# A streaming Conformer step on 8 cores: the convolution's LayerNorm inside the attention turns, and four smaller moves of order

## The chip, the cores and the metric

The kernel runs on the 8 cores of one Trainium2 chip (cores 0 to 3 are die 0, cores 4 to 7 die 1). Each core has five engines with queues of their own: TensorE (PE, matmuls and transposes, with its weight loads as PEld), VectorE (DVE), ScalarE (ACT), GpSimd (POOL) and SyncE (SP), which here only starts DMAs. GpSimd starts DMAs too. Engines wait for each other through semaphores, and each works through its own list in order. The metric is the device time in microseconds (us) of the slowest core.

## The reference

One layer of a hybrid encoder: one RMSNorm, one input projection, then chunked band attention (8 heads of 64) beside a convolution module (512 channels, depthwise, 31 taps), an output projection, and a SwiGLU block. 2048 prompt frames, and 32 sample frames with a cache of 512 keys.

```python
def trunk_layer(x, kv_past, conv_past, ...):
    z = rmsnorm(x, g_mix) @ w_in
    q, k, v, u = jnp.split(z, [ATTN_WIDTH, 2 * ATTN_WIDTH, 3 * ATTN_WIDTH], axis=-1)
    ...
    if kv_past is None:
        o_attn = band_attention_prompt(q, k, v, rel_table)
    else:
        o_attn, new_k, new_v = band_attention_sample(q, k, v, kv_past[0], kv_past[1], rel_table)
    o_conv, new_conv = conformer_conv(u, conv_past, w_dw, b_dw, ln_g, ln_b)
    x = x + jnp.concatenate([o_attn, o_conv], axis=-1) @ w_out
    h = rmsnorm(x, g_ffn)
    x = x + (jax.nn.silu(h @ w_gate) * (h @ w_up)) @ w_down

def conformer_conv(u_glu, conv_past, w_dw, b_dw, ln_g, ln_b):
    a, g = jnp.split(u_glu, 2, axis=-1)
    u = a * jax.nn.sigmoid(g)
    ...
    y = jax.nn.silu(layernorm(y, ln_g, ln_b))
```

Everything is float32. All products keep near-float32 precision by splitting each operand into a high part, rounded to the type fp32r, and a low part, the rest: hi x hi, lo x hi and hi x lo are added up.

## The kernel before

**Tiling.** Each core owns 256 prompt frames and 4 sample frames (W = 260 columns) and computes the 512 frames of the halo again (NT = 800 columns in all). Channels lie on the 128 partitions. Weights come in 96 units of 128 x 1024 floats (512 KB), in five slots (unit n is in slot n % 5), and a slot is free when TensorE has done unit n - 5 (`unit_done`): units 0 to 7 for u (W_U), 8 to 11 for v (W_V), 12 to 19 for q and k (W_QK), 20 to 27 for the output projection (W_OUT), 28 to 71 for gate and up (W_GU), 72 to 95 for down.

**High and low parts.** Most units land as `w_raw` (SP's queue); ScalarE makes `w_hi` (`high`), and VectorE or GpSimd makes `w_lo = w_raw - w_hi` (`low`, `lows`). Units 10 to 24 but for 22 take another way, with two DMAs of GpSimd's queue: `load_high` lands `w_hi`, `negate` writes -w_hi into `w_lo` (ScalarE, or VectorE for units 23 and 24), and `add_raw` adds the raw unit to that by an accumulating DMA. GpSimd's list alternates: `load_high(n)`, then `add_raw(n - 1)`, so each waits for the one before it.

**Stages.** (1) u: eight units over 318 columns; `first_unit` is written by hand, as its inputs `a_hi`, `a_lo` are made while it runs. (2) v. (3) Runs and turns. A run is one product of a q or k unit with 256 to 288 columns, 16 in all (four for each pair of heads). A turn is the attention of one head for 128 frames: `score` (TensorE), `shift` (VectorE: add the bias, take the minimum), `exponential` (ScalarE), `normalize` (VectorE), `turn` (five transposes on TensorE), `copy_turned` (ScalarE). Every four turns `weigh` multiplies the shares with v. There are 17 turns; the 16th, number 15, is the sample's (`score_sample`, `weigh_sample`, `turn_sample`). In turns 0 to 10 (`THREE` = 11) run t + 5 goes ahead of score t + 1, and the convolution's taps are done by VectorE in between; three score buffers are used from turn 11 on. (4) Output projection: parts over the attention's channels first, then over the convolution's. (5) Gate and up, units 28 to 71; (6) down, 24 units; (7) the last norm and the output.

**LayerNorm of the convolution.** `ln_total` sums the channels in turn 7, TensorE takes the mean in turn 9 (`column_mean` into bank 7), VectorE centres four tiles (`ln_centre`), ScalarE squares them (`ln_square`), GpSimd adds the squares (`add_ln_squares`, three adds), TensorE takes their mean (`ln_var`), ScalarE makes the root with Ln and Exp (`ln_log`, `ln_root`), and VectorE multiplies.

**Second norm.** `column_mean` over the squares of x1 (`ffn_sum`) stands behind unit 30 (`i == 2`); ScalarE then takes the root, changes its table, and does silu of f = 0, and only then the high part of unit 32.

The order in which ScalarE works through turns 0 to 10 is:

```python
for t in range(THREE):
    if t + AHEAD < RUNS:
        pack_high(t + AHEAD)
    exponential(t + 1)
    copy_turned(t)
    if t >= 2 and pv_pair(t - 2) is not None:
        take_high(pv_pair(t - 2))
    if t in NEGATE_AT:
        negate(NEGATE_AT[t])
```

Of the kernel before, what the change touches and what calls it, by code (L numbers as in the profile page):

```python
# [20 lines left out]
ACT = mybir.ActivationFunctionType  # L21
# [81 lines left out]
RUN_TAPS, TURN_TAPS = 3, 3  # L103
LN_SUM, LN_MEAN = 7, 9
X_BANK = 5
LOG_EXP, SIGMOID, SILU = "natural_log_exp_and_others", "sigmoid_and_others", "silu_and_others"
W_S = DEC

NEGATE_AT = {0: W_QK + 6, 1: W_QK + 7, 4: W_OUT, 5: W_OUT + 1}
RAW = (W_OUT + 2,)  # L110
# [35 lines left out]
def build(nc, w_units, x_u, x_h, x_t, consts, band_bias, cache_kT, cache_v, s_bias, ck_part, cv_part,  # L146
          y_out, k_out, v_out, vs_out, u_out, us_out, ck_out, cv_out):
    ctx = ExitStack()
    with ctx:
# [325 lines left out]
        def _(pool):  # L475
# [41 lines left out]
            load_high(casts[0])  # L517
            for before, n in zip(casts, casts[1:]):
                load_high(n)
                add_raw(before)  # L520
# [9 lines left out]
            add_ln_squares(2, 3, 4, 0)  # L530
            add_ln_squares(0, 2, 4, 2)
            add_raw(casts[-1])
            lows(CAST_TO, UNITS)
# [7 lines left out]
        def _(pe):  # L541
# [53 lines left out]
            def first_unit():  # L595

                out = bank(0)[:, 0:NU]

                for k in range(KD):
                    if k == 0:  # L600
                        pe.wait_ge(w0_hi, 1)
                    elif k == KD // 2:
                        hi_wait(0)
                    pe.wait_ge(au_hi, k + 1)
                    pe.wait_ge(au_lo, k + 1)
                    wh = w_hi[:, 0, k * P:(k + 1) * P]
                    pe.matmul(out, wh, a_hi[:, k, C_U:NT], start=k == 0, stop=False)
                    pe.matmul(out, wh, a_lo[:, k, C_U:NT], start=False, stop=False)
                    if k == 1:
                        pe.wait_ge(x_squared, 2)  # L610
                        sums(1)
                lo_wait(0)
                for k in range(KD):
                    last = pe.matmul(out, w_lo[:, 0, k * P:(k + 1) * P], a_hi[:, k, C_U:NT], start=False,
                                     stop=k == KD - 1)
                last.then_inc(unit_done, 1)
# [169 lines left out]
            def column_mean(out, ones, src):  # L786
                return pe.matmul(out, ones[:, :], src, start=True, stop=True)
# [31 lines left out]
            for t in range(THREE):  # L819
                if t + AHEAD < RUNS:  # L820
                    run(t + AHEAD)
                if t == LN_MEAN:

                    pe.wait_ge(run_evac, RUNS - 2)
                    pe.wait_ge(ln_sum, 1)
                    column_mean(bank(7)[:, 0:W], ones_c, ssum[:, 0:W]).then_inc(ln_mean, 1)
                score(t + 1)
                if t and pv_pair(t - 1) is not None:

                    weigh(pv_pair(t - 1))  # L830
                turn(t)
# [5 lines left out]
            pe.wait_ge(out_lo, 2)  # L837
            fill(FILL)
            score(12)
# [10 lines left out]
            turn(14)  # L850
            pe.wait_ge(ln_added, 3)
            column_mean(bank(7)[:, 0:W], ones_c, ln_squares(0)).then_inc(ln_var, 1)
            turn(SAMPLE_TURN)
            turn(16)
            weigh_sample()
            weigh(3, (1, 2, 3))
            turn_sample()
            weigh(3, (4, 0, 5))
            for j in (0, 1, 3, 4, 2):
# [32 lines left out]
            for i in range(2):  # L892
                ffn_part(i, KD - 1, KD)
            for i in range(2, 2 * FF):
                f, up = divmod(i, 2)
                if i < KD:
                    pe.wait_ge(x1_done, i + 1)
                else:

                    pe.wait_ge(prod_done if up else gate_scaled, f - 3)  # L900
                if i == 7:
                    pe.wait_ge(ffn_root, 1)
                project(W_GU + i, bank(BANKS[i % 8])[:, 0:W], lambda k: f_hi[:, k, :], lambda k: f_lo[:, k, :],
                        range(KD)).then_inc(unit_done, 1)
                if i == 2:
                    pe.wait_ge(sq1_added, KD)
                    column_mean(bank(BANKS[7])[:, 0:W], ones_d, ssum[:, 0:W]).then_inc(ffn_sum, 1)

# [25 lines left out]
        def _(act):  # L934
# [188 lines left out]
# [6 lines that stand above are left out]
                    take_high(pv_pair(t - 2))  # L1129
                if t in NEGATE_AT:  # L1130
                    negate(NEGATE_AT[t])
                if t == 8:
                    highs(W_OUT + 2, W_OUT + 3)
                if t == LN_MEAN:
                    ln_square(0)
                    ln_square(1)
            for t in (11, 12):
                exponential(t + 1)
                copy_turned(t)
            exponential(14)  # L1140
            ln_square(2)
            ln_square(3)
            copy_turned(13)
            exponential(SAMPLE_TURN)
            take_high(2)
            copy_turned(14)
            exponential(16)
            act.wait_ge(ln_var, 1)
            act.activation(ssum[:, 0:W], bank(7)[:, 0:W], ACT.Ln, bias=LN_EPS).then_inc(ln_log, 1)
            act.wait_ge(ln_log, 1)  # L1150
            act.activation(ssum[:, 0:W], ssum[:, 0:W], ACT.Exp, scale=-0.5).then_inc(ln_root, 1)
            copy_turned(SAMPLE_TURN)
            copy_turned(16)
            act.preload_act_table_set(SILU)
            act.wait_ge(px_done, 1)
            act.activation(sx[:, :], bank(7)[:, 0:P], ACT.Copy).then_inc(px_copied, 1)
            act.wait_ge(px_turned, 1)
            for e in range(2):
                last = act.activation(oa_hi[half(e), 0:FT, OWN:W], sample_out(e), ACT.Copy)
            last.then_inc(ox_hi, 1)  # L1160

            def swish(k):
# [18 lines left out]
            for j in range(KD):  # L1181
# [5 lines left out]
                highs(*HIGHS_X1[j])  # L1187
            act.preload_act_table_set(LOG_EXP)
            act.wait_ge(ffn_sum, 1)
            act.activation(rstd[:, 0:W], bank(BANKS[7])[:, 0:W], ACT.Ln, bias=RMS_EPS).then_inc(ffn_log, 1)  # L1190
# [4 lines left out]
            for f in range(FF):  # L1195
                act.wait_ge(gate_scaled, f + 1)
                act.activation(tmp[:, f % 3, 0:W], tmp[:, f % 3, 0:W], ACT.Silu).then_inc(silu_done, 1)
                highs(W_GU + 2 * f + 4, W_GU + 2 * f + 5)
                act.wait_ge(prod_done, f + 1)
# [20 lines left out]
        def _(dve):  # L1220
# [250 lines left out]

            for t in range(THREE):
                if t + AHEAD < RUNS:
                    evacuate(t + AHEAD)
# [13 lines left out]
                if t == LN_SUM:  # L1488
                    ln_total()
                if t == LN_MEAN:  # L1490
                    ln_centre(0)
                    ln_centre(1)
                    lows(W_OUT + 2, W_OUT + 3)
            shift(12)
# [4 lines left out]
            normalize(13)  # L1499
            ln_centre(2)  # L1500
            ln_centre(3)
            shift(SAMPLE_TURN)
# [195 lines left out]
```

## Time and profile before

| | us |
|---|---|
| median of 3 runs | 398.3 (397.09 to 398.64) |
| the profiled execution, whole | 397.09 |
| its span, core 4 (slowest) | 395.2 |
| spans of the cores | 391.4 to 395.2 |
| busy on core 4: PE | 376.3 (95%) |
| DVE, ACT, POOL | 248.8 (63%), 225.0 (57%), 106.9 (27%) |
| HBM read, mean rate | 71.07 MB, 186 GB/s |

A span runs from a core's first to its last instruction; the profiled execution's time is 1.9 us longer than that of its slowest core. Busy times of PE come from matmuls whose ends overlap in the pipeline, so the distance from one start to the next is what a matmul costs, not its own duration.

### The profile page before, as it was taken

The numbers are of one execution on the slowest core, as the hardware profiler recorded it, in microseconds if no ns is written. First come the engines' busy times: TensorE is split into PE (matmuls) and PEld (weight loads), VectorE is DVE, ScalarE is ACT, GpSimd is POOL, SyncE is SP. The second block draws the span as 40 slices with busy tenths as digits, with TensorE's granted clock in tenths as the row PEclk, the third lists the DMA queues.
The fourth block names the chain that finished last, engine by engine and source line by source line (L and its number), as shares of the span: only waits on it lengthen the run. The fifth ranks groups of instructions, "written<-read, shape, count | busy, mean of one in ns | idle before, by whom it ended". The sixth has DMA issues, their size and how long they took to land.

```text
span 395.2 us, 7195 instructions; the slowest of 8 cores (391.4 to 395.2 us)
## 1 busy us (share of the span) xinstructions
PE 376.3 (95%) x2890; PEld 355.9 (90%) x2890; DVE 248.8 (63%) x477; ACT 225.0 (57%) x378; POOL 106.9 (27%) x78
## 2 busy tenths in 40 slices
PE   8899999999989997899999999999999999999992
PEld 7799877898878986589989999999999999999991
DVE  3869975998977969824939954454345453453522
ACT  3486297865765666754855555554555455454431
POOL 2001111122110011300006544433443443354422
PEclk9999999999999999999999999999999999999997
DMA  7998779984996759806744455655566666666612
GB/s 174 326 276 233 199 77 287 248 192 96 245 243 177 184 158 278 164 4 185 241 161 160 167 197 172 184 187 182 191 175 192 175 196 182 200 197 194 212 43 108
DMA packets 23512, 73.73 MB, mean 187 GB/s; under 512 B 3604, under 2 KB 4244, under 8 KB 23352
## 3 DMA queue, kind: packets, MB, share of 16 engines
q1 hardware_dynamic: 19160, 58.32, 49.6%
q0 software_dynamic: 4032, 14.68, 16.5%
q8 instruction: 23, 0.38, 0.4%
q10 hardware_dynamic: 288, 0.28, 0.2%
q14 instruction: 9, 0.07, 0.1%
HBM read 71.07 MB, written 2.45 MB: 186 GB/s over the span
## 4 chain that ended last, share of the span: by engine, by line
PE 65%; DMA 13%; DVE 10%; ACT 4%; issue 4%; POOL 2%; POOLq 0%; SPq 0%; DVEq 0%
DMA w_hi<-w_units 10%; PE s_psum L567 9%; PE s_psum L562 9%; PE s_psum L563 8%; PE a_psum L563 6%; PE a_psum L567 6%; PE a_psum L562 6%; DVE y L1281 4%; PE r_psum L562 3%; PE r_psum L563 3%; PE r_psum L567 3%; DVE y L1303 2%; PE o_psum L762 2%; PE o_psum L563 2%; PE o_psum L567 2%
## 5 line engine op out<-in xcount | busy, mean ns | idle before, releaser
L937 ACT ACTIVATE w_hi<-w_raw 128x1024 fp32r<-128x1024 f32 x81 | 85.6, 1058 | 54.0 <-DMA w_raw<-w_units 54.0
L490 POOL TENSOR_TENSOR w_lo<-w_raw,w_hi 128x1024 fp32r<-128x1024 f32 x32 | 78.4, 2450 | 137.2 <-ACT w_hi L937 137.2
L1234 DVE TENSOR_TENSOR w_lo<-w_raw,w_hi 128x1024 fp32r<-128x1024 f32 x50 | 61.7, 1235 | 30.4 <-ACT w_hi L937 30.4
L562 PE MATMUL s_psum<-f_hi,w_hi 128*128 128x260 f32 x168 | 41.4, 284 | 0.8 <-ACT w_hi L937 0.8
L563 PE MATMUL s_psum<-f_lo,w_hi 128*128 128x260 f32 x168 | 41.0, 282 | 0.0
L1281 DVE SCALAR_TENSOR_TENSOR y<-u,cst,y 128x256 f32<-128x256 f32 x80 | 33.8, 481 | 0.7
L509 POOL DMA_DIRECT2D w_lo<-w_units x14 | 12.7, 910 | 76.4 <-ACT w_lo L942 68.3
L562 PEld LDWEIGHTS s_psum<-f_hi,w_hi 128*128 128x128 f32 x168 | 31.6, 188 | 1.0 <-issue 1.0
L563 PEld LDWEIGHTS s_psum<-f_lo,w_hi 128*128 128x128 f32 x168 | 31.7, 188 | 0.0
L567 PE MATMUL s_psum<-f_hi,w_lo 128*128 128x260 f32 x168 | 23.6, 283 | 0.2 <-POOL w_lo L490 0.2
L501 POOL DMA_DIRECT2D w_hi<-w_units x14 | 10.6, 761 | 42.4 <-PE a_psum L567 36.9
L567 PEld LDWEIGHTS s_psum<-f_hi,w_lo 128*128 128x128 f32 x168 | 21.5, 188 | 0.5 <-POOL w_lo L490 0.5
L563 PE MATMUL s_psum<-p_lo,w_hi 128*128 128x260 f32 x88 | 21.6, 283 | 0.0
L562 PE MATMUL a_psum<-f_hi,w_hi 128*128 128x260 f32 x88 | 21.5, 282 | 0.0
L562 PE MATMUL s_psum<-p_hi,w_hi 128*128 128x260 f32 x88 | 21.5, 281 | 0.0
L563 PE MATMUL a_psum<-f_lo,w_hi 128*128 128x260 f32 x88 | 21.5, 282 | 0.0
L562 PE MATMUL a_psum<-a_hi,w_hi 128*128 128x256 f32 (+3 forms) x80 | 21.4, 297 | 0.0
L563 PE MATMUL a_psum<-a_lo,w_hi 128*128 128x256 f32 (+3 forms) x80 | 20.8, 291 | 0.0
L1200 ACT ACTIVATE p_hi<-tmp 128x260 fp32r<-128x260 f32 x22 | 9.3, 422 | 18.8 <-DVE tmp L1565 18.8
L942 ACT ACTIVATE w_lo<-w_hi 128x1024 fp32r<-128x1024 f32 x12 | 12.5, 1053 | 12.3 <-DMA w_hi<-w_units 12.3
L1080 ACT ACTIVATE kp<-kT 64x256 fp32r<-64x256 f32 x24 | 10.0, 415 | 14.3 <-DVE kT L1371 14.0
L1044 ACT ACTIVATE prods<-u,cst 128x256 f32<-128x256 f32 x40 | 16.5, 494 | 1.0 <-DVE y L1303 1.0
(335 smaller groups left out, 1066.7 us busy)
## 6 DMA issues: line engine op xcount, KB each, us to landing
w_raw<-w_units SPq DMA_DIRECT2D x81, 512.0 KB, 4.6
w_hi<-w_units POOLq DMA_DIRECT2D x14, 512.0 KB, 10.5
w_lo<-w_units POOLq DMA_DIRECT2D x14, 512.0 KB, 7.8
comb<-band_bias SPq DMA_DIRECT2D x14, 320.0 KB, 7.1
xh<-x_h SPq DMA_DIRECT2D x4, 482.0 KB, 8.4
xt_halo<-x_t SPq DMA_DIRECT2D x1, 1536.0 KB, 12.0
xu<-x_u SPq DMA_DIRECT2D x4, 318.0 KB, 7.3
cache<-cache_kT SPq DMA_DIRECT2D x1, 1024.0 KB, 8.7
```

The source lines that it names most:

```text
L490: pool.tensor_tensor(w_lo[:, n % SLOTS, :], w_raw[:, n % SLOTS, :], w_hi[:, n % SLOTS, :].bitcast(F32), ALU.subtract).then_inc(lo_done["po ...
L501: pool.dma_start(w_hi[:, n % SLOTS, :], w_units[n]).then_inc(hi_landed[n % SLOTS], 16)
L509: pool.dma_start(w_lo[:, n % SLOTS, :], w_units[n], accum_op=ALU.add).then_inc(lo_landed[n % SLOTS], 16)
L562: pe.matmul(out, wh, hi(k), start=start and k == kts[0], stop=False)
L563: pe.matmul(out, wh, lo(k), start=False, stop=False)
L567: last = pe.matmul(out, wl, hi(k), start=False, stop=stop and k == kts[-1])
L937: act.activation(w_hi[:, n % SLOTS, :], w_raw[:, n % SLOTS, :], ACT.Copy).then_inc(hi_done, 1)
L942: act.activation(w_lo[:, n % SLOTS, :], w_hi[:, n % SLOTS, :].bitcast(F32), ACT.Copy, scale=-1.0).then_inc(negated, 1)
L1044: last = act.activation(prods[:, g % 3, c, :], u[:, c, t:t + OWN], ACT.Copy, scale=cst[:, C_WDW + c * TAPS + t:C_WDW + c * TAPS + t + 1])
L1080: last = act.activation(kp[half(e), n % 2, e, c0:c1], kT[half(e), n % 2, c0:c1], ACT.Copy)
L1234: dve.tensor_tensor(w_lo[:, n % SLOTS, :], w_raw[:, n % SLOTS, :], w_hi[:, n % SLOTS, :].bitcast(F32), ALU.subtract).then_inc(lo_done["dve ...
L1281: dve.scalar_tensor_tensor(out=y[:, c, 0:OWN], in0=u[:, c, t:t + OWN], scalar=w, in1=y[:, c, 0:OWN], op0=ALU.mult, op1=ALU.add).then_inc(t ...
```

## The change

Five moves, and what goes with them; no arithmetic changes.

1. `first_unit`: the low-part matmuls of k = 0 to 5 go between k = 5 and k = 6 of the high part.
2. `NEGATE_AT`: ScalarE's negations of units 18 and 19 come in turns 1 and 2, not 0 and 1.
3. LayerNorm: the mean goes ahead of run 14 (turn 9), all four centrings and the low part of unit 22 ahead of VectorE's `evacuate(14)`, all four squares to the end of ScalarE's turn 8, the mean of squares to turn 10 behind run 15, Ln and Exp behind turn 10. On GpSimd's list the three adds go ahead of `load_high(24)` and `add_raw(23)`.
4. Last turns: on TensorE `weigh_sample` goes ahead of `turn(16)`, `weigh(3)` is in one piece behind `turn_sample`; on ScalarE `copy_turned(15)` goes ahead of `exponential(16)`, and the table of silu is loaded behind the sample's output. Two of the four fill matmuls (each two passes) ahead of score 12 go.
5. Second norm: `column_mean` goes ahead of unit 30, and the high part of unit 32 ahead of the root.

```diff
-NEGATE_AT = {0: W_QK + 6, 1: W_QK + 7, 4: W_OUT, 5: W_OUT + 1}
+NEGATE_AT = {1: W_QK + 6, 2: W_QK + 7, 4: W_OUT, 5: W_OUT + 1}
...
-            for before, n in zip(casts, casts[1:]):
+            for before, n in zip(casts, casts[1:-1]):
                 load_high(n)
                 add_raw(before)
...
             add_ln_squares(0, 1, 2, 0)
             add_ln_squares(2, 3, 4, 0)
             add_ln_squares(0, 2, 4, 2)
+            load_high(casts[-1])
+            add_raw(casts[-2])
             add_raw(casts[-1])
...
-                lo_wait(0)
-                for k in range(KD):
-                    last = pe.matmul(out, w_lo[:, 0, k * P:(k + 1) * P], a_hi[:, k, C_U:NT], start=False,
-                                     stop=k == KD - 1)
+                    elif k == 5:
+                        lo_wait(0)
+                        for m in range(6):
+                            pe.matmul(out, w_lo[:, 0, m * P:(m + 1) * P], a_hi[:, m, C_U:NT], start=False, stop=False)
+                for k in (6, 7):
+                    last = pe.matmul(out, w_lo[:, 0, k * P:(k + 1) * P], a_hi[:, k, C_U:NT], start=False, stop=k == 7)
...
             for t in range(THREE):
-                if t + AHEAD < RUNS:
-                    run(t + AHEAD)
                 if t == LN_MEAN:
...
                     column_mean(bank(7)[:, 0:W], ones_c, ssum[:, 0:W]).then_inc(ln_mean, 1)
+                if t + AHEAD < RUNS:
+                    run(t + AHEAD)
+                if t == LN_VAR:
+                    pe.wait_ge(ln_added, 3)
+                    column_mean(bank(7)[:, 0:W], ones_c, ln_squares(0)).then_inc(ln_var, 1)
                 score(t + 1)
...
-            fill(FILL)
+            fill(FILL // 2)
...
             turn(14)
-            pe.wait_ge(ln_added, 3)
-            column_mean(bank(7)[:, 0:W], ones_c, ln_squares(0)).then_inc(ln_var, 1)
             turn(SAMPLE_TURN)
+            weigh_sample()
             turn(16)
-            weigh_sample()
-            weigh(3, (1, 2, 3))
             turn_sample()
-            weigh(3, (4, 0, 5))
+            weigh(3)
...
+            pe.wait_ge(sq1_added, KD)
+            pe.wait_ge(x1_done, KD)
+            column_mean(bank(BANKS[7])[:, 0:W], ones_d, ssum[:, 0:W]).then_inc(ffn_sum, 1)
             for i in range(2, 2 * FF):
...
-                if i == 2:
-                    pe.wait_ge(sq1_added, KD)
-                    column_mean(bank(BANKS[7])[:, 0:W], ones_d, ssum[:, 0:W]).then_inc(ffn_sum, 1)
...
-                if t == 8:
+                if t == LN_MEAN - 1:
                     highs(W_OUT + 2, W_OUT + 3)
-                if t == LN_MEAN:
-                    ln_square(0)
-                    ln_square(1)
+                    for k in range(FT):
+                        ln_square(k)
+            act.wait_ge(ln_var, 1)
+            act.activation(ssum[:, 0:W], bank(7)[:, 0:W], ACT.Ln, bias=LN_EPS).then_inc(ln_log, 1)
+            act.wait_ge(ln_log, 1)
+            act.activation(ssum[:, 0:W], ssum[:, 0:W], ACT.Exp, scale=-0.5).then_inc(ln_root, 1)
...
             exponential(SAMPLE_TURN)
             take_high(2)
             copy_turned(14)
+            copy_turned(SAMPLE_TURN)
             exponential(16)
...
-            copy_turned(SAMPLE_TURN)
-            copy_turned(16)
-            act.preload_act_table_set(SILU)
             act.wait_ge(px_done, 1)
             act.activation(sx[:, :], bank(7)[:, 0:P], ACT.Copy).then_inc(px_copied, 1)
+            copy_turned(16)
...
             last.then_inc(ox_hi, 1)
+            act.preload_act_table_set(SILU)
...
             act.preload_act_table_set(LOG_EXP)
+            highs(W_GU + 4, W_GU + 5)
             act.wait_ge(ffn_sum, 1)
...
-                highs(W_GU + 2 * f + 4, W_GU + 2 * f + 5)
+                if f:
+                    highs(W_GU + 2 * f + 4, W_GU + 2 * f + 5)
...
             for t in range(THREE):
+                if t == LN_MEAN:
+                    for k in range(FT):
+                        ln_centre(k)
+                    lows(W_OUT + 2, W_OUT + 3)
                 if t + AHEAD < RUNS:
                     evacuate(t + AHEAD)
                 shift(t + 1)
...
-                if t == LN_MEAN:
-                    ln_centre(0)
-                    ln_centre(1)
-                    lows(W_OUT + 2, W_OUT + 3)
...
             normalize(13)
-            ln_centre(2)
-            ln_centre(3)
             shift(SAMPLE_TURN)
```

The squares 2 and 3 also leave ScalarE's place behind `exponential(14)`, and Ln and Exp theirs behind `exponential(16)`.

## Rows read from the trace of the kernel before

**Rows 1.** The page's head line.

```profile
span 395.2 us, 7195 instructions; the slowest of 8 cores (391.4 to 395.2 us)
```

**Rows 2.** The page's 40 slices: TensorE's busy tenths and its granted clock, core 4.

```profile
PE   8899999999989997899999999999999999999992
...
PEclk9999999999999999999999999999999999999997
```

**Rows 3.** Timeline, first unit, core 4: start, us, engine, what, [idle before <- releaser].

```profile
11.47 1.22 DVE L1234 TENSOR_TENSOR w_lo<-w_raw,w_hi 128x1024 fp32r<-128x1024 f32 x1
...
13.31 0.39 PE L607 MATMUL s_psum<-a_hi,w_hi 128*128 128x318 f32 x1 [0.97 <-DVE a_lo L1241]
...
14.13 1.31 PE L614 MATMUL s_psum<-a_hi,w_lo 128*128 128x318 f32 x8
...
15.86 2.35 DVE L1234 TENSOR_TENSOR w_lo<-w_raw,w_hi 128x1024 fp32r<-128x1024 f32 x2
...
17.63 1.31 PE L567 MATMUL s_psum<-a_hi,w_lo 128*128 128x318 f32 x8
```

**Rows 4.** Timeline, turns 1 to 3, core 4.

```profile
111.15 1.06 ACT L942 ACTIVATE w_lo<-w_hi 128x1024 fp32r<-128x1024 f32 x1 [2.58 <-DMA w_hi<-w_units]
...
114.55 0.44 PE L724 MATMUL s_psum<-kp,q_hi 128*128 128x384 f32 x1 [1.28 <-ACT pT L1102]
```

**Rows 5.** Timeline, turns 9 to 12, core 4.

```profile
144.79 0.43 DVE L1365 SCALAR_TENSOR_TENSOR qT<-a_psum,rstd 128x260 f32<-128x260 f32 x1 [2.43 <-PE a_psum L567]
...
148.29 1.23 PE L567 MATMUL a_psum<-a_hi,w_lo 128*128 128x288 f32 x8
...
149.15 0.75 DVE L1439 TENSOR_TENSOR y<-y,r_psum 128x260 f32<-128x260 f32 x2
149.82 1.22 DVE L1234 TENSOR_TENSOR w_lo<-w_raw,w_hi 128x1024 fp32r<-128x1024 f32 x1
150.96 0.45 DVE L1371 TENSOR_TENSOR kT<-a_psum,rstd 128x288 f32<-128x288 f32 x1
...
153.18 0.41 PE L724 MATMUL a_psum<-kp,q_hi 128*128 128x384 f32 x1 [1.62 <-DVE kp L1386]
```

**Rows 6.** Timeline: GpSimd's accumulating load and an add; VectorE without and beside the add.

```profile
145.58 0.92 POOL L509 DMA_DIRECT2D w_lo<-w_units  x1
...
156.06 0.55 DVE L1425 TENSOR_SCALAR kT<-kT,stats 128x640 f32<-128x640 f32 x1
...
158.09 0.97 POOL L527 TENSOR_TENSOR tmp<-tmp 128x260 f32<-128x260 f32 x1
...
158.30 1.12 DVE L1425 TENSOR_SCALAR probs<-probs,stats 128x640 f32<-128x640 f32 x1
```

**Rows 7.** Timeline, last turns, core 4.

```profile
164.37 0.83 ACT L1086 ACTIVATE probs<-probs,stats 128x640 f32<-128x640 f32 x1 [0.22 <-DVE stats L1418]
...
166.08 0.57 ACT L1094 ACTIVATE pTx<-a_psum 128x512 f32<-128x512 f32 x1
166.13 0.77 PE L747 MATMUL s_psum<-ident,probs 128*128 128x128 f32 x5 [1.72 <-DVE probs L1425]
166.83 1.08 PE L779 MATMUL r_psum<-cache,pTx 128*32 128x128 f32 x32
...
168.19 1.52 PE L762 MATMUL o_psum<-pT_last,v 128*64 128x256 f32 x12
...
170.92 0.39 PE L562 MATMUL r_psum<-oa_hi,w_hi 128*128 128x260 f32 x1
```

**Rows 8.** Timeline, gate and up units 30 to 33, core 4.

```profile
203.27 0.60 PE L787 MATMUL o_psum<-ssum,ones_d 128*128 128x260 f32 x2
...
207.57 0.36 PE L562 MATMUL s_psum<-f_hi,w_hi 128*128 128x260 f32 x1 [0.83 <-ACT w_hi L937]
...
209.96 1.23 PE L567 MATMUL s_psum<-f_hi,w_lo 128*128 128x260 f32 x8 [0.25 <-POOL w_lo L490]
```

**Rows 9.** GpSimd's loads of w_hi, 30 to 160 us: issue to landing, core 4.

```profile
DMA to landing us min/median/max: 6.9/10.5/16.9
```

More of the change, by code:

```diff
@@ L103 @@
 RUN_TAPS, TURN_TAPS = 3, 3
-LN_SUM, LN_MEAN = 7, 9
+LN_SUM, LN_MEAN, LN_VAR = 7, 9, 10
 X_BANK = 5
@@ L1140, in _ @@
             exponential(14)
-            ln_square(2)
-            ln_square(3)
             copy_turned(13)
@@ L1146, in _ @@
             copy_turned(14)
+            copy_turned(SAMPLE_TURN)
             exponential(16)
[L1148 to L1151, printed above, removed]
-            copy_turned(SAMPLE_TURN)
-            copy_turned(16)
-            act.preload_act_table_set(SILU)
             act.wait_ge(px_done, 1)
             act.activation(sx[:, :], bank(7)[:, 0:P], ACT.Copy).then_inc(px_copied, 1)
+            copy_turned(16)
             act.wait_ge(px_turned, 1)
```

## The prediction, made before the changed kernel was run

> **What bounds the kernel now.** First the page's head line: core 4 is the slowest at 395.2 us [rows 1]; the profiled execution took 397.09, so 1.9 us lie outside the span. Then the slices: TensorE is at nine tenths nearly everywhere at full granted clock, with dips around 109 to 118 us, 148 to 168 us and at the end [rows 2]. So the kernel is bound by TensorE's own work, and a change of order can win only what TensorE waits. I then read the timeline at each dip and looked at the releaser behind each wait. The change touches five: k = 6 of the first unit, waiting for VectorE's `a_lo` [rows 3]; score 4, waiting for ScalarE's copy [rows 4]; score 12, waiting for VectorE's `kp` [rows 5]; turn 16, waiting for VectorE's shares [rows 7]; and unit 32, waiting for its high and low part [rows 8]. From 118 to 148 us and from 212 us on TensorE is dense [rows 2], so what is won ahead of those stretches is carried through them. The tail is not touched.
>
> **First unit.** `w_lo` of unit 0 is done at 11.47 + 1.22 = 12.69 us, and TensorE sits idle 0.97 us until 13.31 [rows 3]. Eight low matmuls start 0.144 us apart ((1.31 - 0.30) / 7), so six cost 0.87. From about 12.9 (an estimate, with 0.2 for the semaphore) they end at 13.75; four high-part matmuls and two low ones at the same pace end at 14.62, where the eight low ones before ended at 14.13 + 1.15 = 15.28: 0.66 us won. What is late next is `w_lo` of unit 1: VectorE makes two in a row from 15.86, the first done at about 17.08 and seen at 17.25, whereas TensorE would now ask for it at 17.63 - 0.66 = 16.97 [rows 3]. That gives back 0.28. I take 0.35. Above, 0.66. Below, nothing: the loads of the next stages are triggered by TensorE but land after 6.9 to 16.9 us [rows 9], and where a landing sets the end, an earlier trigger in a busy queue brings nothing.
>
> **Negations a turn later.** In turn 1 ScalarE stands 2.58 us at the negation of unit 19, whose high part lands at 111.15; behind it on its list are `pack_high(7)`, `exponential(3)` and `copy_turned(2)`, and for that copy TensorE waits 1.28 us ahead of score 4 [rows 4]. A turn later the same negation finds its data and costs its 1.06 us in a place where ScalarE had to wait for run 8 anyway. The number of negations stays. The wait is worth 1.28 counted from the modelled end of the last matmul, and about 0.2 more by starts. I take 1.5. Above, no more than ScalarE's own 2.58; below, nothing, if the landing of unit 18 or 19 only stops another engine. GpSimd's `add_raw(18)` and `(19)` now come later, and `load_high(20)`, `(21)` are queued behind them: those parts are first read in runs 14 and 12 and in the output stage, over 15 us later, against an `add_raw` landing of about the same order as the loads' median 10.5 [rows 9]. That cover would have to shrink by 5 us to cost anything.
>
> **LayerNorm in the turns.** Score 12 waits until 153.18 for `pack_low(15)`. Run 15 ends at 148.29 + 1.23 = 149.52, but VectorE comes to its evacuation at 150.96, as two centrings (0.75) and the low part of unit 22 (1.22) stand ahead [rows 5]. The change puts four centrings (2 x 0.75 = 1.5) and that low part, 2.7 us in all, ahead of `evacuate(14)`, where VectorE was idle for 2.43 us until 144.79 [rows 5]; the mean comes a run earlier, so the work fits but for about 0.35 us. That delays `pack_high(14)` and `exponential(10)` by as much, and turn 10 on TensorE comes well behind them. Evacuation 15 is then 1.4 us earlier. Against this, the mean of squares goes in ahead of score 11: a `column_mean` costs 0.43 (its 0.60 less 0.17 for the pipeline's tail) [rows 8]. Score 11, shift 11 and `pack_low(15)` follow each other, so score 12 comes about 0.75 us earlier, in a gap of 1.62 [rows 5]. Ln and Exp (0.8 us) fall where ScalarE waits for shift 12. The two filler matmuls fewer lie in the same gap and are worth nothing.
>
> The tight place is GpSimd. Its adds can begin when `add_raw(21)` is issued, at 145.58 + 0.92 = 146.5; three of 0.97 end at 149.4 [rows 6], just when run 15 ends. And VectorE suffers beside them: a `normalize` of 0.55 took 1.12 while an add ran [rows 6]. So each add can cost VectorE, or VectorE the add, some 0.57.
>
> The Trainium skill (SBUF — State Buffer, SBUF: two separate sides) says that VectorE in a two-port mode or with two SBUF inputs and a GpSimd instruction that reads SBUF exclude each other for the whole instruction. The row agrees: the normalize ended 0.36 us after the add. By that rule an add could hold VectorE for its whole 0.97, and three would cost up to 2.9 where the row gives 1.7; the sum below would be some 1 us smaller in the bad case.
>
> **Last turns.** Between 158 and 164 us VectorE and ScalarE lose work (two centrings, two squares, the slow normalize), and TensorE a `column_mean`; so shift 16 comes nearly 1 us earlier. But `exponential(16)`, at 164.37 before, now stands behind `copy_turned(15)`, whose larger half alone takes 0.57 [rows 7] (0.8 with the other), itself behind turn 15. So exponential 16 and turn 16 (166.13) win only about 0.1. The gain is behind them: `weigh_sample` (166.83 to 168.19, 1.36 us) moves into the idle 1.72 ahead of turn 16, where it just fits. Before, weigh 3, `turn_sample` and the rest took 168.19 to 170.92, 2.7 us [rows 7]. Now turn 16 from 166.0, its copy and `turn_sample` end at about 167.5, and `weigh(3)` takes 2.4 (2.7 less `turn_sample`): the output stage starts at 170.0, 0.9 us earlier. The table of silu (now later) hides behind the 15 attention parts of the output stage. Both LayerNorm and last turns end in this same instant, so they are one term: I take 0.8. Above, 1.4, if score 12 gains the full evacuation; below, a loss of 0.9: 0.8 less 3 x 0.57 if the adds hold up `ln_var` every time.
>
> **Second norm.** The mean is taken 24 matmuls earlier, one unit of 2.87 us, for which the squares are ready. `w_hi` of unit 32 stood behind the root, two table loads and a silu; now it stands ahead of all. TensorE's waits are 0.83 and 0.25 [rows 8]. By starts: unit 31 would end at 203.27 + 0.43 + 2.87 = 206.6, unit 32 starts at 207.57, 0.98 late; its 16 high-part matmuls (0.12 apart) would bring the low ones to 209.49, they start at 209.96, 0.47 late. Together 1.45, and I take 1.5, since the first restart is slow too. Above, 1.6; below, 1.1 by idle time alone, and nothing if ScalarE now stands at the load of unit 32 with the root behind it.
>
> **Sum.** 0.35 + 1.5 + 0.8 + 1.5 = 4.15, say 4.2 us: 397.1 - 4.2 = 392.9 for the profiled execution. That one is the fastest of three; the median is 1.2 above it, so I predict 398.3 - 4.2 = 394.1. The fastest core (391.4 [rows 1]) may have less to win, but it has 3.8 us in hand.
>
> **Rivals.**
> - *More than the sum*: VectorE's and ScalarE's lighter list from 158 us pulls turn 16 as well, some 1.3 us: 392.8. For it: four instructions less. Against: the copy put ahead of exponential 16. Chance 0.08.
> - *GpSimd's adds hold the turns*: the LayerNorm term goes from +0.8 to -0.9, sum 2.5: 395.8. For it: no margin at 149.4 [rows 5, 6]. Against: only some VectorE instructions there collide. Chance 0.12.
> - *Landings take back the early gains*: terms 1 and 2 give nothing, the rest 2.3: 396.0. For it: landings between 6.9 and 16.9 us [rows 9], ScalarE's wait was for one. Against: 0.97 of the first wait is VectorE's. Chance 0.12.
> - *No change*: the waits move to the next engine everywhere, 398.3. Against: dense stretches between the places. Chance 0.04.
> - *Slower, by the clock*: filler is taken from the weakest stretch (seven tenths busy, 148 to 158 us [rows 2]). If the clock falls there from 2.4 to 1.2 GHz until the output stage is dense, some 10 to 15 us of matmuls take twice as long, less 3 to 4 us of waits that they fill: about +10, or 404. It decides once more than 6.2 us of dense matmuls run at half clock. Against: the granted clock stood at full with a gap of 1.62 us and fell only in the tail [rows 2, 5]. Chance 0.04. The Trainium skill (TensorE: Matmul & The Clock Gate, What's actually happening) says that the throttled state is the default and activity lifts it, which speaks for that rival; this trace shows the drop only behind the last dense matmuls.
>
> The sum itself: 0.60. Range for 8 in 10: 391.6 (all upper bounds but ScalarE's 2.58, a gain of 5.5 on the fastest run) to 396.8 (takes in the GpSimd and the landing rival with 0.8 us of scatter). A measurement of this kernel can tell about 0.5%, 2 us, from no change. Faster by more than that: 0.60 + 0.08 + 0.09 + 0.08 = 0.85; within: 0.10; slower: 0.05.
>
> **What would show it.** First unit: no idle ahead of k = 6, a short one at unit 1's low part. Turns: no wait ahead of score 4; ScalarE's two negations without a wait for DMA; evacuation 15 less than 0.3 us behind run 15; score 12 under 1 us of wait; `ln_var` directly behind run 15. Last turns: the 40 matmuls of `weigh_sample` ahead of turn 16. Second norm: no wait from unit 30 to 34. I am wrong if TensorE waits for `ln_added`, if ScalarE's wait for a landing comes back in turn 2, or if the clock row shows less than 9 before the last slice.

## The result, and the profile after

| | before | after |
|---|---|---|
| median, us | 398.32 (397.09 to 398.64, 4 runs) | 392.87 (392.04 to 393.00, 4 runs) |
| profiled execution, us | 397.09 | 392.76 |
| spans of the cores, us | 391.4 to 395.2 | 388.1 to 390.9 |

The ratio is 0.9867, with a 95% interval of 0.9841 to 0.9892. Between medians that is 5.4 us, between the two profiled executions 4.3 us; predicted were 4.2.

First the head line and the slices of the page after (core 0 is the slowest), as in [rows 1, 2].

```profile
span 390.9 us, 7188 instructions; the slowest of 8 cores (388.1 to 390.9 us)
...
PE   7899999999999998899999999999999999999992
...
PEclk9999999999999999999999999999999999999998
```

The dip at 109 to 118 us is gone, the one behind 148 us is shallower, and the granted clock is whole up to the last slice. Now the timeline place by place, on core 0 (start, us, engine, what, [idle before <- releaser]). The first unit, which answers to [rows 3]:

```profile
11.91 1.23 DVE L1237 TENSOR_TENSOR w_lo<-w_raw,w_hi 128x1024 fp32r<-128x1024 f32 x1
...
13.20 1.15 PE L617 MATMUL s_psum<-a_hi,w_lo 128*128 128x318 f32 x6 [0.42 <-DVE w_lo L1237]
...
14.18 0.31 PE L609 MATMUL s_psum<-a_hi,w_hi 128*128 128x318 f32 x1
...
14.77 0.46 PE L619 MATMUL s_psum<-a_hi,w_lo 128*128 128x318 f32 x2
...
16.30 2.35 DVE L1237 TENSOR_TENSOR w_lo<-w_raw,w_hi 128x1024 fp32r<-128x1024 f32 x2
...
17.57 1.43 PE L569 MATMUL s_psum<-a_hi,w_lo 128*128 128x318 f32 x8
```

TensorE starts the six low matmuls 0.06 us after `w_lo` is made (11.91 + 1.23 = 13.14), and k = 6 follows without idle. Unit 1's low part starts at 17.57, 0.09 behind its own `w_lo` (about 16.30 + 2.35 / 2 = 17.48): VectorE is late next, as foreseen. Turns 1 to 3, against [rows 4]:

```profile
108.29 1.04 ACT L946 ACTIVATE w_lo<-w_hi 128x1024 fp32r<-128x1024 f32 x1
...
112.25 1.04 ACT L946 ACTIVATE w_lo<-w_hi 128x1024 fp32r<-128x1024 f32 x1
...
113.11 0.34 PE L728 MATMUL s_psum<-kp,q_hi 128*128 128x384 f32 x1
```

Both negations find their data, and score 4 starts without a wait. Turns 9 to 12, against [rows 5, 6]:

```profile
140.47 1.43 DVE L1442 TENSOR_TENSOR y<-y,r_psum 128x260 f32<-128x260 f32 x4
141.82 1.22 DVE L1237 TENSOR_TENSOR w_lo<-w_raw,w_hi 128x1024 fp32r<-128x1024 f32 x1
...
144.74 1.02 POOL L527 TENSOR_TENSOR tmp<-tmp 128x260 f32<-128x260 f32 x1
145.58 1.17 DVE L1385 TENSOR_TENSOR q_lo<-qT,q_hi 64x256 fp32r<-64x256 f32 x1 [0.45 <-ACT q_hi L1081]
145.60 0.86 POOL L527 TENSOR_TENSOR tmp<-tmp,ssum 128x260 f32<-128x260 f32 x1
...
146.60 0.76 POOL L527 TENSOR_TENSOR tmp<-tmp 128x260 f32<-128x260 f32 x1
146.78 0.79 DVE L1396 COPY qx<-qT 64x4 f32<-64x4 f32 x2
147.50 0.63 PE L791 MATMUL r_psum<-tmp,ones_c 128*128 128x260 f32 x2
...
148.60 0.45 DVE L1374 TENSOR_TENSOR kT<-a_psum,rstd 128x288 f32<-128x288 f32 x1
...
150.82 0.41 PE L728 MATMUL a_psum<-kp,q_hi 128*128 128x384 f32 x1 [1.12 <-DVE kp L1389]
```

The adds end at 147.36, just in time for the mean of squares at 147.50. But two signs that the prediction named are missed: score 12 still waits 1.12 us, not under 1, and the evacuation of run 15 starts 0.9 us behind the run (which ends at about 147.66, where the mean follows it), not 0.3: beside the adds VectorE's `q_lo` took 1.17 us and the copies 0.79, and where no add runs they take 0.42 and 0.34 (rows of the kernel without adds, below). Last turns, against [rows 7]:

```profile
161.94 0.57 ACT L1098 ACTIVATE pTx<-a_psum 128x512 f32<-128x512 f32 x1
162.42 0.81 ACT L1090 ACTIVATE probs<-probs,stats 128x640 f32<-128x640 f32 x1
162.57 1.08 PE L783 MATMUL r_psum<-cache,pTx 128*32 128x128 f32 x32 [0.83 <-ACT pTx L1098]
...
164.16 0.77 PE L751 MATMUL s_psum<-ident,probs 128*128 128x128 f32 x5 [0.17 <-DVE probs L1428]
...
165.72 2.38 PE L766 MATMUL o_psum<-pT_last,v 128*64 128x256 f32 x24 [0.69 <-ACT pT_last L1106]
```

The wait of 1.72 us has become three: 0.83 for the copy, 0.17 for the shares, and a new one of 0.69 ahead of `weigh(3)`. Together they are 1.69 us, so the new order hardly shortened TensorE's idle time. Gate and up, against [rows 8]:

```profile
197.37 0.60 PE L791 MATMUL o_psum<-ssum,ones_d 128*128 128x260 f32 x2
...
199.73 1.12 PE L569 MATMUL a_psum<-f_hi,w_lo 128*128 128x260 f32 x8
...
202.61 1.12 PE L569 MATMUL s_psum<-f_hi,w_lo 128*128 128x260 f32 x8
```

From here the units follow each other 2.88 us apart without a wait.

**The stages.** Since both traces hold all eight cores, a stage can be measured from the start of one matmul to the start of another, which shuts out when a core started. Mean over the cores, lowest and highest in brackets:

| from, to | before | after | won |
|---|---|---|---|
| second half of first `w_hi` made, unit 1's low part | 6.21 (6.19 to 6.26) | 5.71 (5.68 to 5.78) | 0.50 |
| unit 1's low part, score 0 | 77.12 (76.89 to 78.21) | 77.44 (77.00 to 78.35) | -0.32 |
| score 2, score 5 | 14.86 (13.54 to 15.91) | 13.28 (on all) | 1.58 |
| score 9, score 12 | 15.09 | 14.58 | 0.51 |
| score 12, output stage | 17.74 | 17.23 | 0.51 |
| low parts of units 30 to 33, less the mean's 0.43 before | 10.20 | 8.64 | 1.56 |

The five gains are 4.7 us together. In the second row 0.3 is lost. On the cores that wait for nothing there (six before, four after) it takes 76.89 us before and 77.00 to 77.02 after, so 0.11 of the first unit's gain is given back; on the others TensorE waits, 0.3 to 1.0 us of it for VectorE's `kp` ahead of score 0. The mean span of the eight cores fell from 393.6 to 389.5 us, by 4.1. Along the slowest core of each profile (4 before, 0 after) everything adds up to the 4.3 us of the profiled executions.

Medians, ratios and mean spans below are of the runs in which no die was held at a lower granted clock; `a_again`, `a_no_first` and `a_fill0` have none such, nor do the runs of before beside them (near 0.9 for much of the span), so of these only stages at a granted clock of 1.00 are compared.

### The profile page after: what moved, and what is told of

Read it like the earlier page. It is cut to its first block, busy times and chain, and to the rows that moved or that the text cites. A ratio compares the mean times of both kernels' runs of the same rounds, so it can differ in the third digit from the quotient of the medians.

```text
span 390.9 us, 7188 instructions; the slowest of 8 cores (388.1 to 390.9 us)
## 1 busy us (share of the span) xinstructions
PE 374.2 (96%) x2886; PEld 354.8 (91%) x2886; DVE 241.1 (62%) x477; ACT 223.7 (57%) x378; POOL 106.8 (27%) x78
## 4 chain that ended last, share of the span: by engine, by line
PE 66%; DVE 12%; DMA 11%; issue 4%; ACT 4%; POOL 1%; POOLq 0%; SPq 0%; DVEq 0%
PE s_psum L564 8%; PE s_psum L569 8%; PE s_psum L565 8%; DMA w_hi<-w_units 7%; PE a_psum L565 6%; PE a_psum L564 6%; PE a_psum L569 6%; DVE y L1284 4%; PE r_psum L564 3%; PE r_psum L565 3%; PE r_psum L569 3%; DMA w_raw<-w_units 3%; PE o_psum L766 2%; DVE y L1306 2%; DMA xu<-x_u 2%
## 5 line engine op out<-in xcount | busy, mean ns | idle before, releaser
L1199 ACT ACTIVATE tmp<-tmp 128x260 f32<-128x260 f32 x22 | 9.3, 424 | 16.4 <-DVE tmp L1559 16.3
L1559 DVE TENSOR_TENSOR tmp<-s_psum,rstd 128x260 f32<-128x260 f32 x10 | 4.3, 429 | 23.1 <-PE s_psum L569 23.1
```

## The experiments

**Four parts alone, each on the kernel before.** They shared the runs of before (median 397.48 us).

```diff
 # b_neg
-NEGATE_AT = {0: W_QK + 6, 1: W_QK + 7, 4: W_OUT, 5: W_OUT + 1}
+NEGATE_AT = {1: W_QK + 6, 2: W_QK + 7, 4: W_OUT, 5: W_OUT + 1}
 # b_first: only first_unit as in the change
 # b_ffn: only the second norm's mean and the high part of unit 32
 # b_ln: the LayerNorm's moves and the halved fill; last turns in the old order
```

> Kernel before with the negations of units 18 and 19 a turn later, nothing else. Theory (the prediction's term was too small, because the wait for a landing differs from core to core and from run to run, and the slowest core is the one that had the longest): score 4 and score 3 wait for no copy on any core, all cores need the same time from score 2 to score 12 (47.6 us, as the one undisturbed core of before did), and the time falls by 2.3 to 3 us. Rival (the term as predicted): by 1.3 to 1.8 us. Rival (the landing stops another engine): under 0.5 us.

> Kernel before with only the first unit's low part moved ahead of k = 6. Theory: unit 1's low part comes 0.4 to 0.5 us earlier against the second half of w_hi of unit 0, and the time falls by 0.3 to 0.5 us. Rival (landings or VectorE's taps take it back): 0, and the score 0 wait for VectorE grows by the same amount on the cores that have it.

> Kernel before with only the second norm's mean ahead of unit 30 and the high part of unit 32 ahead of the root. Theory: TensorE starts unit after unit 2.87 us apart from 30 on, waits of 0.83 and 0.25 us gone, time down by 1.5 us. Rival (ScalarE stands at the load of unit 32): root later than before, at most 0.5 us won.

> Kernel before with only the LayerNorm inside the turns (and two fill matmuls fewer ahead of score 12); the last turns in their old order. Theory: score 12 comes 0.75 us earlier against score 2 on every core, and since VectorE, ScalarE and TensorE lose work behind it the output stage starts 0.8 to 1.3 us earlier. Rival (GpSimd's adds hold the turns): score 12 no earlier, TensorE waits ahead of the second mean, time up by 0 to 1 us.

| kernel | median, us | ratio (95%) | won by the ratio | mean span of the cores, and how far the slowest lies above it | won by the mean span | won by the stages, in the mean |
|---|---|---|---|---|---|---|
| before | 397.48 | | | 393.8, 2.0 | | |
| b_neg | 395.39 | 0.9940 (0.9919 to 0.9960) | 2.4 | 392.5, 1.0 | 1.3 | 1.58 |
| b_first | 396.57 | 0.9969 (0.9955 to 0.9983) | 1.2 | 393.4, 1.2 | 0.4 | 0.38 (0.5 on six cores) |
| b_ffn | 395.60 | 0.9949 (0.9927 to 0.9971) | 2.0 | 392.3, 1.6 | 1.5 | 1.56 |
| b_ln | 396.74 | 0.9977 (0.9959 to 0.9996) | 0.9 | 393.4, 1.5 | 0.4 | 0.84 |

All four parts win alone. The mean span and the slowest core say different things. The mean spans follow the stages for `b_first` and `b_ffn`. The time of all four gained 0.5 to 1.1 us more than the mean span, as the slowest core lay less far above it. This happened also where the negations were left alone, and no run shows why. In `b_neg` and `b_ln` the mean span won less than the stages: in their traces the way from the output stage to unit 29's low part took 28.39 us in the mean where the kernel before took 27.88. Whether that takes a gain back or is scatter is not shown.

In `b_neg` score 2 to score 5 takes 13.28 us on all cores, and score 2 to score 12 47.3, where 47.6 was expected. The theory's 2.3 to 3 us came by the time; by the mean span it is the 1.3 of its first rival. Its gain was of two kinds: the waits ahead of scores 3 and 4 (0.31 and 0.85 us in the mean, 2.2 on core 0), and 0.43 between score 4 and score 5 on nearly every core (4.60 to 4.17). For `exponential(3)` stands behind the negation on ScalarE too, so the shares of turn 3 come late, and its transposes wait behind score 4.

In `b_ln` score 9 to 12 wins 0.51, where 0.75 was expected, and score 12 to turn 16 0.33 (12.96 to 12.63). On TensorE turn 16 waits 1.72 us for VectorE's shares in both kernels, so the 0.33 is won on VectorE: in the kernel before, its negation of unit 24 ran beside GpSimd's third add, ahead of shift 16. The first two lines are of the kernel before, the third of `b_ln`, all of core 4:

```profile
161.50 0.94 POOL L527 TENSOR_TENSOR tmp<-tmp 128x260 f32<-128x260 f32 x1
161.75 1.23 DVE L1469 TENSOR_SCALAR w_lo<-w_hi 128x1024 fp32r<-128x1024 f32 x1
```

```profile
160.29 0.69 DVE L1469 TENSOR_SCALAR w_lo<-w_hi 128x1024 fp32r<-128x1024 f32 x1
```

The negation takes 1.23 us on every core of the kernel before and 0.69 on every core once the adds stand in the turns; shift 16 then starts 10.01 us behind score 12, where it was 10.34.

**The negations back, last turns back, and the adds doubled, on the changed kernel.**

```diff
 # a_no_neg
-NEGATE_AT = {1: W_QK + 6, 2: W_QK + 7, 4: W_OUT, 5: W_OUT + 1}
+NEGATE_AT = {0: W_QK + 6, 1: W_QK + 7, 4: W_OUT, 5: W_OUT + 1}
 # a_no_tail: TensorE turn(16), weigh_sample, weigh(3, (1, 2, 3)), turn_sample, weigh(3, (4, 0, 5));
 #   ScalarE exponential(16) ahead of copy_turned(SAMPLE_TURN)
 # a_adds2: each add twice
+                for i in range(2):
+                    if after + i:
+                        pool.wait_ge(ln_added, after + i)
+                    pool.tensor_tensor(ln_squares(to), ln_squares(to), ln_squares(k), ALU.add).then_inc(ln_added, 1)
```

> The changed kernel with the negations of units 18 and 19 back in turns 0 and 1. Theory (ScalarE's wait for the landing holds score 4, then costs once more as turn 3's shares are late behind it): score 2 to score 5 takes 13.28 us on every core of the changed kernel; here 14.3 to 15.6, unlike from core to core, 14.9 in the mean, and score 4 to 5 is back at 4.60 from 4.17. Ratio to the kernel before 0.990 to 0.992. Rival 1 (the move of the LayerNorm or of the first unit made room there, the negations count for less by now): under 0.8 us lost, ratio 0.988. Rival 2 (a shorter first unit makes the landing later for TensorE, so the wait grows): over 2.4 us lost.

`a_no_neg`: 394.67 us, ratio 0.9912 (0.9894 to 0.9929) where the changed kernel had 0.9867. Score 2 to 5 takes 14.69 in the mean, 13.87 to 15.64 by core. On core 2, the slowest, ScalarE again waits for a landing, and TensorE for ScalarE:

```profile
105.32 1.06 ACT L946 ACTIVATE w_lo<-w_hi 128x1024 fp32r<-128x1024 f32 x1 [2.38 <-DMA w_hi<-w_units]
...
108.71 0.45 PE L728 MATMUL s_psum<-kp,q_hi 128*128 128x384 f32 x1 [0.73 <-ACT pT L1106]
110.64 1.06 ACT L946 ACTIVATE w_lo<-w_hi 128x1024 fp32r<-128x1024 f32 x1 [1.98 <-DMA w_hi<-w_units]
...
114.03 0.45 PE L728 MATMUL s_psum<-kp,q_hi 128*128 128x384 f32 x1 [0.77 <-ACT pT L1106]
```

The theory holds (1.4 us in the mean, 2.4 on that core), the term does not shrink beside the others, and both rivals fall.

> The changed kernel with the last turns in their old order on TensorE and ScalarE. Theory from the traces (score 12 to the output stage takes 17.74 us before, 17.41 with the LayerNorm alone, 17.22 with the whole change): the new order is worth 0.2 us, so 17.41 here, and the time within 0.3 us of the changed kernel, 393.1. Rival (my prediction's working: the sample's weighing fills the gap, 0.9 us earlier at the output stage, most of it from the order): 17.9 or more here, time 393.5 or more.

`a_no_tail`: 393.34 us, ratio 0.9881 (0.9862 to 0.9900). Score 12 to the output stage takes 17.41 to 17.43 us on seven cores (12.63 and 4.78): the new order is worth 0.2 us. In the new order turn 16 comes 0.72 us later (13.35), and the way from there to the output stage takes 0.91 less (3.87). The rival falls on these seven.

On core 7 it takes 18.98 us. There the clock fell. Its rows, and its windows (us, then busy time of PE, PEld, DVE, ACT and POOL with their instructions, granted clock, DMA share, GB/s):

```profile
160.75 0.77 PE L751 MATMUL s_psum<-ident,probs 128*128 128x128 f32 x5 [1.71 <-DVE probs L1429]
161.45 1.87 PE L783 MATMUL r_psum<-cache,pTx 128*32 128x128 f32 x32
```

```profile
160.00:161.00 1.00, 0.25 (x2) 0.25 (x3) 0.96 (x4) 0.55 (x2) 0.00 (x0) 1.00 0.87 160
161.00:162.00 1.00, 1.00 (x17) 0.83 (x19) 1.00 (x4) 0.44 (x1) 0.00 (x0) 0.79 1.01 197
162.00:163.00 1.00, 1.00 (x28) 0.87 (x18) 0.05 (x1) 0.98 (x2) 0.00 (x0) 0.50 0.53 102
...
165.00:166.00 1.00, 1.00 (x9) 0.42 (x5) 0.00 (x0) 0.00 (x0) 0.00 (x0) 1.00 0.00 0
```

TensorE had stood 1.71 us ahead of turn 16, and behind its restart the granted clock was 0.50 for some 3 us; the 32 matmuls of `weigh_sample` took 1.87 us for 1.08, and the core lost 1.6 us. The same wait of 1.71 or 1.72 us stands on all eight cores of six traced kernels (before, the four parts and this one), and on the other 47 cores the clock stayed at 1.00 behind it.

> The changed kernel with each of GpSimd's three adds of the squares done twice (the square sums are then counted more than once, so the variance is another; the work elsewhere is the same). Theory (the third add ends when run 15 ends, so there is no slack): three adds of 0.75 to 1.0 us more push the mean of squares, score 11 and score 12 by 2.3 to 2.8 us, score 10 to 11 goes from 4.60 to about 7, score 12 to the end stays. Ratio to before 0.993. Rival (the adds end early enough and TensorE's list hides them, as rows of other stages on GpSimd are hidden): under 0.8 us.

`a_adds2` (its variance, and with it its output, is another): 395.86 us, ratio 0.9942 (0.9924 to 0.9960). Score 10 to 11 takes 7.34 for 4.60. On core 1 the adds last 5.33 us (144.04 to 149.37) where they took 2.62, so 2.71 more. Run 15's eight low matmuls start 0.134 us apart from 145.74 on, so without a wait the mean would have come at 146.81; it came at 149.42, 2.61 later. The slack was some 0.1. The rows of core 1, and its windows as above, show something that no theory held:

```profile
144.04 1.82 POOL L528 TENSOR_TENSOR tmp<-tmp 128x260 f32<-128x260 f32 x2
...
145.74 1.23 PE L570 MATMUL a_psum<-a_hi,w_lo 128*128 128x288 f32 x8
...
147.83 1.54 POOL L528 TENSOR_TENSOR tmp<-tmp 128x260 f32<-128x260 f32 x2
149.42 1.15 PE L792 MATMUL r_psum<-tmp,ones_c 128*128 128x260 f32 x2 [2.46 <-POOL tmp L528]
150.00 0.89 PE L729 MATMUL s_psum<-kp,q_hi 128*128 128x384 f32 x1
```

```profile
149.00:150.00 1.00, 0.58 (x2) 0.48 (x3) 0.00 (x0) 0.00 (x0) 0.90 (x2) 0.77 0.98 326
150.00:151.00 1.00, 1.00 (x5) 0.90 (x4) 0.00 (x0) 0.00 (x0) 0.00 (x0) 0.50 1.11 340
151.00:152.00 1.00, 1.00 (x6) 1.00 (x6) 0.32 (x1) 0.00 (x0) 0.00 (x0) 0.50 1.06 229
152.00:153.00 1.00, 1.00 (x7) 1.00 (x6) 0.95 (x4) 0.46 (x1) 0.00 (x0) 0.52 1.07 252
153.00:154.00 1.00, 0.79 (x6) 0.63 (x6) 0.93 (x4) 1.00 (x4) 0.00 (x0) 1.00 1.03 258
```

Behind the stall of 2.46 us the clock fell from full to half (2.4 to 1.2 GHz), and the matmuls of score 11 started nearly twice as far apart. It came back within 4 us. The same on cores 2, 3, 4 and 6, which lost 0.6 to 0.9 us each, core 1 included, between score 10 and the output stage; on 0, 5 and 7, which stalled as long, it stayed at 1.00.

**A better version: TensorE sums the squares.**

```diff
-            add_ln_squares(0, 1, 2, 0)
-            add_ln_squares(2, 3, 4, 0)
-            add_ln_squares(0, 2, 4, 2)
...
-                if t == LN_VAR:
-                    pe.wait_ge(ln_added, 3)
-                    column_mean(bank(7)[:, 0:W], ones_c, ln_squares(0)).then_inc(ln_var, 1)
...
-            fill(FILL // 2)
+            pe.wait_ge(ln_squared, FT)
+            for k in range(FT):
+                last = pe.matmul(bank(7)[:, 0:W], ones_c[:, :], ln_squares(k), start=k == 0, stop=k == FT - 1)
+            last.then_inc(ln_var, 1)
             score(12)
```

> The changed kernel without GpSimd's three adds: TensorE takes the mean of the four squares with four accumulating matmuls of the same tile behind turn 10, in the gap ahead of score 12, in place of the fill there. Theory (beside the adds VectorE's q_lo took 1.17 us for 0.42 and a copy 0.79 for 0.34, which makes the evacuation of run 15 late by 0.8, and the mean stood on the path ahead of score 11 with 0.43): score 10 to 11 4.17, score 12 0.4 to 0.8 us earlier, time 392.2 to 392.5. Rival (the later mean makes Ln and Exp, and behind them the packing on ScalarE, late): no change or a loss of up to 0.5 us.

392.28 us, ratio 0.9847 (0.9825 to 0.9870). On every core score 4 to 12 is 0.61 us shorter and score 12 to turn 16 0.11 longer, so the output stage starts 0.50 us earlier; score 10 to 11 fell to 4.33, not 4.17. Its rows, core 4:

```profile
145.29 0.42 DVE L1375 TENSOR_TENSOR q_lo<-qT,q_hi 64x256 fp32r<-64x256 f32 x1 [0.45 <-ACT q_hi L1071]
145.75 0.34 DVE L1386 COPY qx<-qT 64x4 f32<-64x4 f32 x2
...
147.44 0.45 DVE L1364 TENSOR_TENSOR kT<-a_psum,rstd 128x288 f32<-128x288 f32 x1
...
148.35 1.48 PE L834 MATMUL r_psum<-tmp,ones_c 128*128 128x260 f32 x6
...
149.92 0.53 PE L718 MATMUL a_psum<-kp,q_hi 128*128 128x384 f32 x1
```

`q_lo` and the copies are back at 0.42 and 0.34, the evacuation of run 15 (147.44) starts right behind the run, and four means (eight passes) fill the wait ahead of score 12, which is no longer one. By the trace this beats both kernels; by the time it can't be told from the changed one, as the intervals overlap.

**The fill.** `a_pe_nofill` is that version without the other fill.

```diff
-            fill(FILL // 2)
             score(14)
```

> The changed kernel with TensorE's four matmuls for the mean of squares in place of GpSimd's adds, and without the one fill that is left, ahead of score 14. Theory (only a stall of some 2.5 us made the clock fall, and the idle ahead of score 14 grows from 0.9 to about 1.3 us): the same stages as with the fill, score 12 to turn 16 13.46 us, granted clock 1.00 there, ratio to before 0.983 to 0.987. Rival (the clock falls for 3 to 4 us once this fill is gone): 0.5 to 1 us more between score 14 and turn 16, on some cores only.

392.22 us, ratio 0.9875 (0.9854 to 0.9896). The idle ahead of score 14 grew from 0.89 to 1.34 us, the clock stayed at 1.00 on all cores, and every stage of the turns is the same to 0.02 us. The rival falls in this trace; the fill bought no time in it.

**Three kernels read by their stages alone.** The changed kernel once more, then with the first unit's old order, then without both fills:

```diff
 # a_fill0
-            fill(FILL // 2)
             score(12)
...
-            fill(FILL // 2)
             score(14)
```

> The changed kernel once more, as the mark for the two that follow. Expected ratio to before 0.985 to 0.989, and by the trace the same stages as in its first run: score 2 to 5 13.28 us, score 11 to 12 3.05, score 12 to the output stage 17.22.

> The changed kernel with the first unit in its old order. Theory (only the wait for a_lo went, 6.20 us to 5.70 between the second half of the first w_hi and unit 1's low part): 0.5 us slower than the changed kernel. Rival (the first unit's order alone measured 1.2 us, with an interval from 0.6 to 1.8; an earlier trigger of the later loads gives the rest): 1.0 to 1.4 us slower.

> The changed kernel without the two fills that are left ahead of scores 12 and 14. With the fills the idle ahead of score 12 is 1.1 us; without them some 1.7 to 2.0 us there and about 2 ahead of score 14. Theory (the clock fell to half in the kernel with doubled adds, on six cores at most, behind a stall of about 2.5 us, and stayed there 3 to 4 us): no drop on most cores, time within 0.3 us of the changed kernel; where it drops, 0.3 to 1.0 us more. Rival (my prediction's clock rival): the clock stays at half until the output stage, 5 us or more lost.

The medians of all their runs are 418.35, 418.87 and 418.50 us, 422.20 for the kernel before, and no ratio is taken. `a_again` repeats the stages that were expected of it: 13.28, 3.05, 17.22. In `a_no_first` the first stage is 6.24 in the mean, as before the change. In `a_fill0` TensorE waits 1.56 us ahead of score 12 and 1.2 ahead of score 14; score 12 to the output stage takes as long as with the fills on six cores, 0.12 and 0.43 us more on cores 0 and 4, and the clock reads 1.00 on all eight.

## Why the prediction was right, and where its terms were off

The total came as forecast: 4.2 us against 4.3 between the profiled executions and 5.4 between medians; 394.1 against 392.87 us, in the range. What each stage won lies near its term, though two sizes on the way were off. The median won more than the sum because the slowest core lay nearer the mean afterwards (1.1 us above it, 2.0 in the runs of before beside the four parts), and the prediction has no term for that. The upper bounds named for its range add up to 5.2 us (0.66 + 1.5 + 1.4 + 1.6), not 5.5. By the terms:

- **First unit**, 0.35 predicted, 0.50 measured at unit 1's low part and 0.39 at score 0 on the cores that wait for nothing. The mechanism is as said; I gave 0.2 us to each release of TensorE by VectorE, and it was 0.06 and about 0.1, which gave back less at unit 1. The ratio of `b_first` is worth 1.2 us (0.7 to 1.8), more than its stage. Its mean span won 0.4, as the stage says; the other 0.8 is that the slowest core lay 1.2 us above the mean and not 2.0. Why the cores lie closer stays open.
- **Negations**, 1.5 predicted, 1.58 in the mean. The view of one core hid that the wait is a lottery: the stage took 0.26 us more than undisturbed on core 7, 2.63 on core 0. The time is that of the slowest core, so it may gain more than the mean: `b_neg` won 2.4 by the ratio and 1.3 by the mean span. But the slowest core also came nearer the mean in the three kernels that kept the old negations, so this part of the gain is not shown to be the negations'. "About 0.2 more by starts" was 0.43.
- **LayerNorm and last turns**, 0.8 predicted, 1.02 measured. The size that was off is score 12: 0.75 predicted, 0.51 measured, as the evacuation came 0.9 us behind the run, not 0.3; without the adds beside VectorE it came at once (`a_pe_squares`). Behind score 12 the prediction's times hold on the timeline of before, with score 12 put 0.5 earlier: shift 16 0.83 us earlier ("nearly 1"), turn 16 0.11 earlier ("about 0.1"), turn 16 to the output stage 3.87 (4.0), and the output stage 1.0 earlier (0.9). What the working did not ask is what the order gives by itself: 0.2 us (`a_no_tail`). The rest, 0.33, is VectorE's (`b_ln`): it comes from the negation of unit 24 that no add holds any more. The prediction did not name that row, and by luck it made up for what score 12 lacked.
- **Second norm**, 1.5 predicted, 1.56 measured.
- **GpSimd's adds.** That they leave no margin was right, and they cost what the row of before had shown: 0.75 us on `q_lo`, 0.45 on the copies. `q_lo` ended 0.29 us behind the second add, less than its own 0.42, and the two copies 0.21 behind the third. The Trainium skill (SBUF — State Buffer, SBUF: two separate sides) says that such a pair excludes each other for the whole instruction; these rows agree in that each ended only behind an add. The price is not fixed: on core 1 of `a_adds2` the same `q_lo`, begun beside an add, took 0.47. As only `q_lo` and a copy were held, the term did not go to -0.9.
- **Landings** did not take back the negations' gain: scores 2 to 5 take the same on every core of every kernel that has them moved. Of the 4.7 us of the five stages, 4.1 came through in the mean span; 0.3 was lost between unit 1's low part and score 0.
- **Clock.** No fall in the changed kernel, as I forecast, with less fill. But the rival's price was wrong: I had the clock stay low until the output stage, at 10 us. Where a stall did bring it down it was back within 4 us, and a core lost 0.6 to 0.9 us (`a_adds2`) or 1.6 (`a_no_tail`).

## What to carry to other kernels

Where TensorE is dense, most of a wait that a dense stretch follows comes through at the end (4.1 of 4.7 us here), and the sum of start-to-start distances over waits on one core forecast the time well. But look at a wait for a DMA on all cores, and compare mean spans as well as times: the time holds the scatter of the slowest core. An engine that waits for a landing holds all that is queued behind it: move that instruction to where the data has landed on every core. Before filling a gap with an instruction from behind it, follow what its own input is queued behind: here the order on ScalarE took back 0.72 of the 0.91 us that the order on TensorE gave. And look for what an instruction ran beside before it was moved: no semaphore ties the negation of unit 24 to the adds, and yet it became 0.54 us shorter when they moved.

## What was not expected of the hardware

- A stall of 2.46 us in dense work brought the clock to half on five of eight cores, for 3 to 4 us, and left it whole on three. A wait of 1.71 us did the same on one core of the 48 that had it. In the first unit it fell on two cores (core 6 of `b_ln`, core 1 of `a_no_neg`) among waits of 0.4 to 1.2 us, and their way to unit 1's low part took 1.4 to 1.5 us more. Cores with the same wait differed, and most of them kept the full clock.
- A GpSimd add of 128 x 260 held even a VectorE copy of 64 x 4: 0.79 us for two beside it, 0.34 alone; and a negation of 128 x 1024 took 1.23 us beside one, 0.69 alone.
- TensorE started 0.06 to 0.15 us after the end of the VectorE instruction that it waited for.
